# An expert's first two weight matrices in one transfer with rows twice as long

### What is the reference?

```python
def hier_moe(h, wg, bg, we, be, w1, w3, w2):
    ...
    flat = g_idx * EXPERTS_PER_GROUP + e_idx                                       # (T, 2)
    gate = jnp.sum(jax.nn.one_hot(flat, N_EXPERTS, dtype=jnp.float32) * (g_w * e_w)[..., None], axis=1)
    hid = (jax.nn.silu(jnp.einsum("td,edf->tef", xt, w1))
           * jnp.einsum("td,edf->tef", xt, w3) * gate[..., None].astype(xt.dtype))  # (T, NE, F)
    return jnp.einsum("tef,efd->td", hid, w2).reshape(B, L, D)
```

### What was edited?

The first two matrices of an expert (one row pair per partition) lie next to each other in memory. They are now one row of 8192 float32 values and one transfer, or one gather; the third matrix keeps its own. The table of gather indices shrinks from three columns to one, and the semaphore counts follow. The bf16 copies and their loads are as before.

```diff
-    w13_f = w13_d.rearrange("l r m -> (l r) m")
+    w13_f = w13_d.rearrange("l (p a) m -> (l p) (a m)", a=2)
...
-            h, n = (d_ws[s], 16) if SOURCE[l][i] == 'kept' else (d_wp[s], 48)
+            h, n = (d_ws[s], 16) if SOURCE[l][i] == 'kept' else (d_wp[s], 32)
...
-            for h in range(2):
-                dve.tensor_scalar(out=r["widx"][:, h, :], in0=wrow[:], scalar1=2.0, scalar2=float(h), op0=ALU.mult, op1=ALU.add)
-            dve.tensor_copy(out=r["widx"][:, 2, :], in_=wrow[:]).then_inc(v_rt.sem, 1)
+            dve.tensor_copy(out=r["widx"][:], in_=wrow[:]).then_inc(v_rt.sem, 1)
...
-            for c in range(3):
-                dst = WEX[l][s][:, c * 4096:(c + 1) * 4096]
+            for a, b, whole in ((0, 8192, w13_f), (8192, 12288, w2_f)):
+                dst = WEX[l][s][:, a:b]
                 if SOURCE[l][i] == 'cast':
-                    pool.dma_start(out=dst, in_=third(l, e, c)).then_inc(d_wp[s], 16)
+                    row = (l * NEXP + e) * 128
+                    pool.dma_start(out=dst, in_=whole[row:row + 128, :]).then_inc(d_wp[s], 16)
                 else:
-                    src, nr = (w13_f, 2 * NEXP * 256) if c < 2 else (w2_f, 2 * NEXP * 128)
-                    pool.indirect_dma_start(out=dst, out_offset=None, in_=src, in_offset=bass.IndirectOffsetOnAxis(ap=R[l]["widx"][:, c, e:e + 1], axis=0),
-                                            bounds_check=limits[nr - 1], oob_is_err=False).then_inc(d_wp[s], 16)
+                    pool.indirect_dma_start(out=dst, out_offset=None, in_=whole, in_offset=bass.IndirectOffsetOnAxis(ap=R[l]["widx"][:, e:e + 1], axis=0),
+                                            bounds_check=limits[2 * NEXP * 128 - 1], oob_is_err=False).then_inc(d_wp[s], 16)
```

More of the change, by code:

```diff
@@ L258, in build @@
         for name, shape, dt in (
-                ("tabs", [128, nti, 4], F32), ("itok", [128, nti], U32), ("idst", [128, nti], U32), ("widx", [128, 3, nov], U32),
+                ("tabs", [128, nti, 4], F32), ("itok", [128, nti], U32), ("idst", [128, nti], U32), ("widx", [128, nov], U32),
                 ("rec", [128, nt, 2, 4], F32), ("row", [128, 2, nt], U32), ("END", None, None),
@@ L1495, in gpsimd_program @@
         for n in sorted({ROWS[l] - 1 for l in range(2)} | {2 * ROWS[l] - 1 for l in range(2)} | {128 * NTL[l] - 1 for l in range(2)} |
-                        {2 * NEXP * 256 - 1, 2 * NEXP * 128 - 1}):
+                        {2 * NEXP * 128 - 1}):
             reg = pool.alloc_register(f"bnd{n}")
```

### Where does the old version spend its time?

The page is one execution under the profiler, slowest core; times in us unless marked ns, Lnnn a source line. Parts: engine busy times, 40 slices in busy tenths (PEclk is TensorE's granted clock), DMA queues, the critical chain, the costliest instruction groups (busy, mean ns, idle before and its releaser), DMA issues.

```text
span 2883.6 us, 40533 instructions; the slowest of 8 cores (2830.0 to 2883.6 us)
## 1 busy us (share of the span) xinstructions
PE 1820.7 (63%) x15753; PEld 1216.5 (42%) x15753; DVE 1091.4 (38%) x1584; ACT 908.5 (32%) x1288; POOL 465.5 (16%) x573
## 2 busy tenths in 40 slices
PE   1959996888515343767644887779925335676720
PEld 1747773344314243555531333335524334455520
DVE  0636563645512111222226554545451111222258
ACT  1648886445102111222212334532112111222210
POOL 1000000000132121344300000000023112333300
PEclk9979997888758676899876997569967677888865
DMA  8599989942589998878984776969778998978877
GB/s 118 84 151 130 132 122 144 150 135 95 115 149 228 218 197 197 194 170 191 206 270 175 197 197 113 133 130 166 201 134 168 215 208 202 217 171 192 185 276 262
DMA packets 105148, 500.46 MB, mean 174 GB/s; under 512 B 45225, under 2 KB 45865, under 8 KB 54162
## 3 DMA queue, kind: packets, MB, share of 16 engines
q0 software_dynamic: 81136, 311.50, 62.5%
q1 hardware_dynamic: 23826, 186.37, 18.7%
HBM read 903.09 MB, written 206.55 MB: 385 GB/s over the span
## 4 chain that ended last, share of the span: by engine, by line
PE 42%; another core or an unknown queue 16%; DMA 15%; DVE 9%; issue 7%; ACT 7%; POOL 1%; DVEq 0%; SPq 0%; ACTq 0%; POOLq 0%
PE ps L682 8%; PE ps L693 6%; PE ps L722 5%; PE ps L631 5%; PE ps L551 5%; PE ps L553 4%; DMA wex<-w 4%; PE ps L532 2%; DMA xs<-xe 2%; DMA ysc<-y,g_idst 2%; ACT z L889 2%; DMA tbl<-g_rec,g_row 2%; DVE lnst L1130 2%; DMA hrow<-hbt 1%
## 5 line engine op out<-in xcount | busy, mean ns | idle before, releaser
L682 PE MATMUL ps<-xT,wex 128*128 128x128 bf16 x6208 | 411.7, 233 | 276.0 <-DMA wex<-w 255.9
L682 PEld LDWEIGHTS ps<-xT,wex 128*128 128x128 bf16 x6208 | 403.2, 106 | 312.5 <-issue 302.7
L693 PE MATMUL ps<-wex,hid 128*128 128x512 bf16 x776 | 228.2, 447 | 179.7 <-DVE hid L1340 173.9
L1348 DVE TENSOR_SCALAR y<-ps,g_tabs 128x512 f32<-128x512 f32 x194 | 143.2, 749 | 456.3 <-DMA ysc<-y,g_idst 359.3
L960 ACT ACTIVATE y<-ps,g_tabs 128x512 f32<-128x512 f32 x194 | 129.6, 687 | 433.9 <-DMA ysc<-y,g_idst 359.2
L852 ACT ACTIVATE z<-ps,cf_sb 32x300 bf16<-32x300 f32 x256 | 236.2, 923 | 32.0 <-PE ps L532 29.5
L1340 DVE TENSOR_TENSOR hid<-ps,sa 128x256 bf16<-128x256 f32 x97 | 41.2, 424 | 486.7 <-ACT sa L953 448.7
L667 PE MATMUL ps<-cb_sb,xg 128*128 128x128 bf16 x1552 | 113.5, 222 | 163.2 <-DMA xg<-hrow,g_itok 144.9
L693 PEld LDWEIGHTS ps<-wex,hid 128*128 128x128 bf16 x776 | 78.0, 109 | 289.7 <-issue 240.7
L1093 DVE SCALAR_TENSOR_TENSOR Y<-ps,cf_sb,fs 32x300 bf16<-32x300 f32 x256 | 134.8, 526 | 154.8 <-ACT fs L866 151.5
L953 ACT ACTIVATE sa<-ps 128x256 f32<-128x256 f32 x97 | 37.3, 384 | 464.8 <-PE ps L682 240.9
(11 more groups left out here) (209 smaller groups left out, 2575.6 us busy)
## 6 DMA issues: line engine op xcount, KB each, us to landing
wex<-w POOLq DMA_DIRECT2D x144, 1024.0 KB
wbf<-w POOLq DMA_DIRECT2D x48, 1024.0 KB, 20.4
wex<-wbf SPq DMA_DIRECT2D x16, 3072.0 KB
hres<-rt SPq DMA_DIRECT2D x17, 1024.0 KB, 6.8
wsl<-win POOLq DMA_DIRECT2D x16, 1024.0 KB, 13.8
rt<-xe SPq DMA_DIRECT2D x9, 1024.0 KB, 7.5
cq_h<-hres SPq DMA_DIRECT2D x9, 1024.0 KB, 10.6
cq_ya<-ysc SPq DMA_DIRECT2D x9, 1024.0 KB, 6.9
```

The costliest lines, as they stand in the source:

```text
L682: m = pe.matmul(PH_[:, c:c + 128], lhsT=w13[:, kc, c:c + 128], rhs=xt[:, kc, :], start=(kc == 0), stop=(kc == NJ - 1))
L693: m = pe.matmul(PS[4 + q][:, :], lhsT=hd[:, f, :], rhs=w2[:, f, q * 512:(q + 1) * 512], start=(f == 0), stop=(f == 1))
L1348: dve.tensor_scalar(out=YS[l][g % NY][:, q * 512:(q + 1) * 512], in0=PS[4 + q], scalar1=R[l]["tabs"][:, t, 2:3], scalar2=None, op0=ALU.mul ...
```

### What were the times without the change?

| | us |
|---|---|
| median of 3 runs (2861.96 to 2901.93) | 2873.38 |
| the profiled execution | 2884.65 |
| its span, slowest core (cores: 2830.0 to 2883.6) | 2883.6 |
| TensorE busy with matmuls | 1820.7 |
| GpSimd busy | 465.5 |
| TensorE waits for expert weights, 850 to 1420 us | 120.8 |
| TensorE waits for expert weights, 2250 to 2800 us | 116.9 |
| TensorE waits for the gathered weights, 850 to 1420 us | 17.9 |
| ScalarE's silu waits, releaser not seen, 1160 to 1400 us | 93.3 (12 times) |

### What did the forecast say?

Bound in the expert stages by early weight waits, then overflow pairs of about 21 us; 2873 less 15 for one gather fewer is 2858 us, other removals inside the rounding; 2828 to 2888 us for 8 in 10.

### Did it help?

Change in run time: -1.0%.

| | us |
|---|---|
| before, median of 20 runs | 2885.39 |
| with the change, median of 20 runs | 2850.00 |
| ratio, 95% interval | 0.9895 (0.9868 to 0.9922) |
| profiled execution after (before) | 2840.12 (2884.65) |
| its span, slowest core, core 0 (before) | 2839.1 (2883.6) |

The change makes the kernel 1.05% faster, about 30 us. In the later sets the kernel before took 2883.29 and 2875.20 us. The ratios compare undisturbed runs only, so they differ a little from the ratios of the medians.

A forecast was written before the change was run, and what follows sets the result against it.

The forecast's parts named there:

- the mechanism: Overflow tiles' loads: if gathers hold up ScalarE's silu, one gather fewer takes 1.3 us off each pair not bound by weights.
- the early waits for weights: Early in each expert stage TensorE waits for landing weights, 120.8 us in the first; expected to stay, same bytes moving.
- The term that was mis-sized: Later in the expert stages: one gather fewer in some 22 pairs, 29 us at 1.3 us each, counted half, 15 us.
- the order: In overflow pairs, silu starts about 1 us after GpSimd's gathers, store and row gather end, long after its matmuls.
- The halving: For the overflow pairs, half of the possible 29 us was counted as gain, 15 us.
- two cases: In the overflow pairs, the order is either a cause, worth 29 us, or chance, worth nothing.
- The rival that was named: Longer rows occupy the in-order queue; early weight waits grow a fifth in both stages, plus 48 us, 2921 us; no separate chance.

### Why was the prediction right, and where a step was off?

**The main cause.** The gain comes from one gather fewer in an unbroken row of GpSimd issues (weight gathers, store, row gather). On some of the cores, the slowest ones among them, TensorE's finished matmuls are reported late while that row runs, so ScalarE's silu, and with it TensorE's next matmuls, start late. On core 0 the report came 4.45 us after the matmuls before and 2.97 us after (medians over the tiles during which an overflow tile's load is issued). With the gathers merged alone the kernel took 0.9877 (0.9769 to 0.9985) of the time before, as with the whole change (0.9895); with the direct transfers merged alone 0.9985 (0.9939 to 1.0031), no difference; with a fourth gather 1.0122 (0.9993 to 1.0252). The same three gathers issued after the report gave 0.9920 (0.9872 to 0.9968): the cores that show the delay took 27.0 us less, the others no less.

**Right: the mechanism, as a conjecture.** The prediction read, from a silu that starts about 1 us after GpSimd's last issue, that the gathers might hold it up, and priced one gather of 0.99 us plus a gap of 0.30 us. On core 0 the delay fell by 1.48 us, and ScalarE's idle time without a releaser by 1.4 us for each of 29 silus (223.9 to 183.2 us in all). The time from one silu to the next across such a load, 11.1 to 11.9 us before, was 9.7 to 9.8 us in most cases.

**Right: the early waits for weights stay.** It said that longer rows move the bytes no faster. Core 0's first stage waited 120.8 us before and 117.6 us after.

**The term that was mis-sized.** It counted 22 pairs of tiles times 1.3 us, 29 us, and took half, 15 us, because the order might be chance. It was no chance: the kernel gained 1.05%, 30 us, and core 0's profiled span 44.5 us. The halving was a weighing of two cases, and no case has that size. The count was low too: 29 silus were late on core 0, and at 1.4 us each that is 41 us. A second core of the profile before shows that the order is no matter of course: on core 4 the same issues hold up nothing (no such wait against 29 on core 0), and from silu to silu such a load took 6.8 us where core 0's took over 11.

**Luck in the time itself.** The forecast of 2858 us is 8 us from the measured 2850 us because two errors ran against each other. It started from 2873 us, the median of three runs, where 20 runs had 2885 us; and its 15 us stand against 35 us between the two medians.

**A case that it did not have.** It took core 0's timeline for that of the kernel. On the cores without the delay the gain is of another kind: in the profiles core 4 went from 2840.7 to 2812.1 us, and its waits for weights from 403.9 to 375.1 us. With the gathers merged alone such cores waited 381 to 392 us for weights, with the transfers merged alone 379 to 390 us. These cores were not the slowest, so this did not set the time; its cause (fewer packets, or fewer issues on GpSimd) was not separated. It does bound what a cure of the delay can give: in the experiments core 0 had no delay and took some 2840 to 2849 us with every kernel.

**The rival that was named** (long rows keep the in-order queue busy, the early waits grow by a fifth, 2921 us) did not come: the first stage's waits were 117.6 us after, and with the direct transfers merged alone the time was unchanged (0.9985).

**What stays open.** Why GpSimd's issues hold back TensorE's reports, and why only on some cores: cores 0 to 3 throughout and cores 6 and 7 for part of the first stage in the profile before, cores 0 to 3 after, cores 4 to 7 in the experiments. How the delay grows with the row is not settled either: with four gathers one of the four delayed cores was at 4.53 us, the value of three. When 1.2 us of plain fills stood in place of the third gather, the row was as long, but the median delay was 0.64 to 0.90 us, so GpSimd's time alone is not the reason; the later start of the gathers in that run may be.

### What carries over to other kernels?

An indirect transfer that moves nothing still has its issue, and a row of such issues can cost engines that have no dependence on it. Read the timelines of several cores for an idle time without a releaser that ends just after GpSimd's last issue; if it is there, merge the gathers of the row, or issue them at a moment at which no report that others wait for falls due. One wait did almost as much here (0.9920) as the whole change (0.9895), and the two did not add: on the delayed cores they gave 27.0 us, 31.2 us (gathers merged alone) and together 31.0 us. Before reading a ratio as the worth of a cure, see which core is now the slowest: here it was often core 0, which had nothing to be cured of.

### What did the runs show of the hardware?

TensorE's semaphore updates came late while GpSimd issued a row of indirect transfers, with no semaphore between them. With two weight gathers ahead of a store and a row gather the median delay was 2.96 to 3.28 us on the four delayed cores of an execution (two executions), with three 4.33 to 4.74 us (two executions), with four 4.53 to 6.52 us (one). On the other cores it was 0.01 us; two of them, in the profile before, had delays of up to 7.9 us for part of one stage. In some loads TensorE's own instructions were torn apart too, with pauses of up to 1.47 us. The Trainium skill's page "Trainium Architecture — The Big Picture", section "What this means for kernel authors", calls the engines independent processors: a matmul on TensorE does not block a copy on VectorE unless a semaphore is put between them. These traces show an exception for another pair, GpSimd's issues and TensorE's reports, with median delays of 2.96 us and more on the delayed cores, and the measurement decides.

A gather of weights took GpSimd 0.99 us, whether it moved 1024 KB, 2048 KB or nothing. The Trainium skill's page "Perfetto Trace Analysis", section "DMA Instruction — SWDGE (GPSIMD)", says that GpSimd's interval in the profile is the making of descriptors and not the movement of data. This case's trace agrees: the 66 gathers with the change took 986 to 997 ns and the 99 before 987 to 1003 ns, full and empty ones alike.
